# Entry of the even layer: who adds the squares of the norm, and in which order the next weights, the token store and the gate weights are issued

### What does this kernel compute?

```python
def merge(ssd_y, gdn_o, z, dtype):                     # end of the first block
    y = jnp.concatenate([ssd_out_norm(...), gdn_out_norm(...)], axis=-1)
    return rms_norm(y.astype(dtype) @ w_out, post_w)
h_lat = h_lat + gate_l[:, None] * merge(ssd_l, gdn_l, z_l, h_lat.dtype)
...
hn = rmsnorm(h, e_norm[j])                             # even layer: mean of h*h over 2048 features
u = hn @ e_w_in[j]                                     # split into q, f, v, z, x, g
```

### Which lines change?

The squares go to the row block's own `mixed` tile instead of a ring of four, so ScalarE no longer waits for adds. VectorE does the 15 adds behind its loop over the row blocks, GpSimd none. ScalarE splits the high parts of 8 more chunks before it waits for the sum, VectorE their low parts between and behind the adds. SyncE loads these 8 chunks ahead of the store of `h`, and `wr` and `wi` wait for the last add. TensorE does 12 of the 16 steps of `f1` before the sum, where it did none.

```diff
@@ MixedInput.act
-            if k >= 5:
-                act.wait_ge(self.added, k - 4)
-            act.activation(self.total if k == 0 else self.y_ring[k % 4], self.h[:, k, :], ACT.Square).then_inc(self.sq_set, 1)
+            act.activation(self.total if k == 0 else self.mixed[k], self.h[:, k, :], ACT.Square).then_inc(self.sq_set, 1)
+        proj.split_high(act, self.base + 3 * proj.ring)
         act.wait_ge(self.sums_ready, 1)
-        act.wait_ge(self.u_set, KD)
@@ MixedInput.dve
         low(KD - 1)
+        for k in range(1, KD):
+            if k == KD // 2:
+                proj.split_low(dve, self.base + 2 * proj.ring + 4)
+            dve.wait_ge(self.sq_set, k + 1)
+            if k > 1:
+                dve.wait_ge(self.added, k - 1)
+            dve.tensor_tensor(self.total, self.total, self.mixed[k], ALU.add).then_inc(self.added, 1)
+        proj.split_low(dve, self.base + 3 * proj.ring)
         dve.wait_ge(self.inv_set, 1)
-
-    def pool(self, pool):
-        for k in range(1, KD):
-            pool.wait_ge(self.sq_set, k + 1)
-            if k > 1:
-                pool.wait_ge(self.added, k - 1)
-            pool.tensor_tensor(self.total, self.total, self.y_ring[k % 4], ALU.add).then_inc(self.added, 1)
@@ even_stage, sync
             proj.sp_upto(sp, KD * plan.LEAD)
+            proj.load_weights(sp, norm.base + 3 * proj.ring)
             sp.wait_ge(norm.h_set, KD)
             sp.dma_start(h_dram.rearrange("b p t -> p b t"), h[:]).then_inc(h_kept, 16)
+            sp.wait_ge(norm.added, KD - 1)
             sp.dma_start(wr[:], a["b_w_r_2"].rearrange("l n c d -> c (l n) d")).then_inc(w_lru_in, 16)
@@ even_stage, tensor
             proj.pe_upto(pe, KD * (plan.LEAD + 3))
+            proj.pe_steps(pe, KD - 4)
             norm.pe_sums(pe)
-            proj.pe_steps(pe, KD // 2)
+            proj.pe_steps(pe, 4)
             pe.wait_ge(norm.inv_set, 1)
@@ even_stage, gpsimd
-            norm.pool(pool)
```

### What does the profiler show before the change?

One profiled execution on the slowest core, in us unless ns is written; L12 is line 12 of the kernel. 1 busy time (PEld: TensorE's weight loads), 2 busy tenths in 40 slices (PEclk: granted clock), 3 DMA queues, 4 the chain that ended last, 5 costly groups with the idle time before them and its releaser, 6 DMA issues. The chain is left out here.

```text
span 4107.8 us, 51248 instructions
## 1 busy us (share of the span) xinstructions
PE 3696.2 (90%) x20224; PEld 3008.7 (73%) x20224; DVE 1970.2 (48%) x3034; ACT 1525.9 (37%) x2526; POOL 422.9 (10%) x327
## 2 busy tenths in 40 slices
PE   7799999899647679889999889997999999979998
PEld 2278888687545568778888768785799878867786
DVE  6644444464566633645555553435543344434454
ACT  1332222244445343355555632324222343432232
POOL 1000000042221000211101140000000000004011
PEclk9999999999878789899999999998999999989999
DMA  9642222223233253143322153326776677654322
GB/s 371 235 133 83 89 85 84 88 55 103 95 96 86 65 163 95 61 120 90 95 83 85 49 174 95 93 80 83 108 116 117 112 97 92 104 83 129 97 88 87
DMA packets 585211, 437.70 MB, mean 107 GB/s; under 512 B 63542, under 2 KB 519682, under 8 KB 583712
## 3 DMA queue, kind: packets, MB, share of 16 engines
q1 hardware_dynamic: 578080, 414.88, 41.5%
q10 hardware_dynamic: 6048, 19.14, 1.2%
q0 software_dynamic: 864, 0.67, 0.1%
HBM read 381.31 MB, written 53.26 MB: 106 GB/s over the span
## 5 line engine op out<-in xcount | busy, mean ns | idle before, releaser
L1766 PE MATMUL ev_acc<-ev_u_hi,ev_w_hi 128*128 128x512 f32 x896 | 374.0, 417 | 44.1 <-DVE ev_u_lo L2550 19.5
L3560 PE MATMUL ta_acc<-ta_x_hi,ta_w_hi 128*128 128x512 f32 x1024 | 403.7, 394 | 10.3 <-DVE ta_x_lo L3701 8.2
L3670 DVE TENSOR_TENSOR ta_w_lo<-ta_w,ta_w_hi 128x512 fp32r<-128x512 f32 x272 | 212.0, 784 | 401.3 <-ACT ta_w_hi L3588 399.8
L3561 PE MATMUL ta_acc<-ta_x_lo,ta_w_hi 128*128 128x512 f32 x1024 | 401.0, 392 | 0.0
L3562 PE MATMUL ta_acc<-ta_x_hi,ta_w_lo 128*128 128x512 f32 x1024 | 400.6, 391 | 0.0
L1789 DVE TENSOR_TENSOR od_w_lo<-od_w,od_w_hi 128x512 fp32r<-128x512 f32 x260 | 177.9, 695 | 416.4 <-ACT od_w_hi L1782 415.6
L1767 PE MATMUL ev_acc<-ev_u_lo,ev_w_hi 128*128 128x512 f32 x896 | 359.3, 401 | 0.0
L1768 PE MATMUL ev_acc<-ev_u_hi,ev_w_lo 128*128 128x512 f32 x896 | 358.9, 401 | 0.0
L3588 ACT ACTIVATE ta_w_hi<-ta_w 128x512 fp32r<-128x512 f32 x272 | 171.2, 631 | 499.0 <-PE ta_acc L3562 468.5
L1766 PE MATMUL od_acc<-od_u_hi,od_w_hi 128*128 128x512 f32 x784 | 318.7, 407 | 26.2 <-DVE od_u_lo L2425 21.6
L1789 DVE TENSOR_TENSOR ev_w_lo<-ev_w,ev_w_hi 128x512 fp32r<-128x512 f32 x256 | 179.2, 720 | 320.8 <-ACT ev_w_hi L1782 320.2
(11 more groups left out here) (610 smaller groups left out, 7894.8 us busy)
## 6 DMA issues: line engine op xcount, KB each, us to landing
od_w<-in_o_w_in_dram SPq DMA_DIRECT2D x260, 256.0 KB, 7.0
mod_w<-in_w_ada_dram SPq DMA_DIRECT2D x12, 4096.0 KB, 20.6
ev_w<-in_e_w_in_dram SPq DMA_DIRECT2D x192, 256.0 KB, 2.9
p_w<-in_w_in_dram SPq DMA_DIRECT2D x72, 512.0 KB, 3.8
ta_w<-in_ple_gate_w_dram SPq DMA_DIRECT2D x128, 256.0 KB, 2.7
z_w<-in_w_in_dram SPq DMA_DIRECT2D x64, 256.0 KB, 3.0
ev_w<-in_w_out_dram SPq DMA_DIRECT2D x64, 256.0 KB, 2.8
ta_w<-in_e_w_out_dram SPq DMA_DIRECT2D x64, 256.0 KB, 2.7
```

The source lines that it names most:

```text
L1766: pe.matmul(out, hi, self.x_hi[:, k, :], start=first, stop=False)
L3560: pe.matmul(bank, hi, hi_x[:, k, :], start=(k == 0), stop=False)
L3561: pe.matmul(bank, hi, lo_x[:, k, :], start=False, stop=False)
L3670: dve.tensor_tensor(w_lo[m % RING][:], w[m % RING][:], w_hi[m % RING][:].bitcast(F32), ALU.subtract).then_inc(lo_set, 1)
```

### How fast was the old version?

| what | before |
|---|---|
| median of 3 runs | 4106.32 us (4105.79 to 4108.87) |
| profiled execution, its own time | 4109.55 us |
| its span | 4107.8 us |
| TensorE busy | 3696.2 us (90%) |
| VectorE busy | 1970.2 us (48%) |
| ScalarE busy | 1525.9 us (37%) |
| GpSimd busy | 422.9 us (10%) |
| row blocks and three jobs abreast | 1689 to 1751 us |
| 1686 to 1740: TensorE waited for the rows' low parts (L2565) | 11.2 us in 5 waits, the longest (the first) 5.1 |
| 1692 to 1706: granted clock of TensorE | 0.50 |
| 1712 to 1726: granted clock of TensorE | 1.00 |

### Did it help?

The kernel needs nearly the same time, 0.26% less.

| | before | after |
|---|---|---|
| median of 10 runs | 4106.35 us (4102.8 to 4109.08) | 4094.49 us (4089.88 to 4104.64) |
| ratio after / before, 95% interval | | 0.9974 [0.9965, 0.9983] |
| profiled execution, its own time | 4109.55 us | 4098.37 us |
| its span | 4107.8 us | 4095.0 us |
| TensorE waited for the rows' low parts (L2563, L2565 before), 1686 to 1740 | 11.2 us in 5 waits | 6.1 us in 4 waits, the first 5.1 |

The change is worth 11.9 us, 0.29%, by the medians. The ratio in the table is that of the means (4106.17 and 4095.53 us), which differ by 10.6 us, 0.26%. As stages ahead of it do not take the same time in every execution, times in the stretch are counted from now on from TensorE's first matmul on a row block of `h` (1692.91 us before, 1688.14 after), and called "at +x".

The account below looks back on a forecast made before the run. TensorE sets the pace, held up by VectorE's low parts, half clock, late weights and the first head's start. Gains of 6.7 + 7.6 + 2.2 + about 0.4, less about 6, make 11 us: forecast 4096 us, range 4090 to 4102.

Parts of the forecast that it names:

- the stretched loop: VectorE's row-block loop, 52 us long: low parts take 1.78 us beside a GpSimd add, 0.74 without; should lose some 14 us.
- what TensorE gets from it: Three jobs abreast: about 3 us at first blocks, 2.01 at the twelfth, about 1.7 of half clock; end near 1744, not 1750.8.
- a possible loss of 1 us: Of the 11 us gained, a longer half clock on TensorE may take 1 us.
- the weight wait: TensorE's next job: weights come ahead of the token store, so the 7.57 us wait goes, with about 2 us of half clock.
- The sum's 15 adds: VectorE's adds, about 0.72 us each with four weight splits between, end near 1744.5, hidden behind three chunks of the next job.
- what is given back: Before the first head: late weights behind the gate weights make a 9 us pause where 3.67 was; about 6 us given back.
- The sum: At the first scores: 6.7 + 7.6 + 2.2 + about 0.4 gained, less about 6 given back: 11 us; scores near 1766, not 1777.23.

### Why was the prediction right in its sum and off in two of its terms?

**The main cause.** Of the 11.9 us that the change gains (4106.35 to 4094.49), the move of the 15 adds away from the row-block loop alone brings 11.4: with only that part, the kernel took 4096.36 us against 4107.81 (by the means of these runs it brings 10.6 of 12.9). Before, an instruction of VectorE that met an add of GpSimd took 1.78 us instead of 0.74, and the loop over 16 row blocks ended 48.3 us after TensorE's first matmul on them; after, it ends at 34.9 us. With the adds given back to GpSimd but started behind the loop, the time stayed down too (4098.21 us), so it is their overlap with VectorE's row-block loop that cost, and not who adds.

The Trainium skill, "SBUF — State Buffer", section "Who interferes with whom", says that a VectorE instruction with two SBUF inputs contends with a GpSimd instruction that reads SBUF, and that the order of issue decides which of the two blocks. The traces here agree: in a kernel with the new order of loads and steps, and GpSimd still adding beside the loop, a low part that began 0.56 us into an add took 1.77 us, while an instruction that had begun 0.05 us ahead of the same add took 0.69.

**Right: the stretched loop.** The prediction said that the loop loses some 14 us; it lost 13.4.

**Too small: what TensorE gets from it.** The prediction gave 6.7 us up to the end of the three jobs abreast: 3 at the first blocks, 2.0 of a wait at the twelfth block, 1.7 of half clock behind that. It was 9.0 us in the first profile (58.0 to 49.0 us after the first matmul), and 7.1 in a second profile of the same kernel; with the adds alone moved it was 7.7, with the adds on GpSimd behind the loop 7.8. The waits came as forecast: the fourth block starts 5.9 us after that matmul instead of 9.0, and the later wait is gone. What was left out is the clock at the first blocks, which the prediction named only as a possible loss of 1 us. Before, the granted clock stood at 0.50 (1.2 GHz) over the first 13 us with waits between the matmuls; after, with the waits down to 0.28 to 0.35 us, the stretch from 6 to 14 us ran at 1.00 (2.4 GHz). In the second profile that stretch had only 0.74, the three jobs ended 1.9 us later, and so did the first scores start. So 2 of the 9.0 us came and went between two executions of one kernel, and what the prediction missed lastingly is 0.4 to 1.1 us.

**Right: the weight wait.** The prediction took away the wait of 7.57 us for the weights of the next job, and about 2 us of half clock behind it. The wait is gone, and of that job's 14 us (1759.48 to 1773.56) some 12.1 are left, the sum not counted. The sum's 15 adds on VectorE are hidden, as forecast: they end 48.9 us after TensorE's first matmul on the row blocks, and TensorE takes the sum at 57.3.

**Wrong in its reason and too dear: what is given back.** The prediction let the first head wait for weights that land late behind the gate weights, a pause of 9 us in place of 3.67; it booked about 6 us for this, where its own two pauses differ by 5.3. The pause was 7.84 us, so 4.2 us were given back, and no load ended it. The gate weights' issues, 3.98 and 6.70 us long before, took 0.37 and 0.58 us once they came 15 us behind the token store, and ScalarE found the next weights landed when it came to split them: no wait stands before its last row here. The pause is a chain that starts at the sum. ScalarE, and then VectorE, in the kernel after:

```profile
1746.53 0.69 ACT L2537 ACTIVATE ev_inv<-ev_misc_bank,ev_eps 128x512 f32<-128x512 f32 x1 [8.53 <-PE ev_misc_bank L2592]
1747.25 0.63 ACT L2539 ACTIVATE ev_inv<-ev_inv 128x512 f32<-128x512 f32 x1
1747.90 1.28 ACT L1804 ACT_TABLE_LOAD   x1
1749.19 0.63 ACT L1804 ACTIVATE ev_sn<-ev_sn 128x512 f32<-128x512 f32 x1
1749.73 0.61 ACT L1805 ACTIVATE ev_sn<-ev_sn 128x512 f32<-128x512 f32 x1
1750.36 1.28 ACT L1801 ACT_TABLE_LOAD   x1
1751.66 0.63 ACT L1801 ACTIVATE ev_q_in<-ev_q_in 128x512 f32<-128x512 f32 x1
1752.19 2.17 ACT L1782 ACTIVATE ev_w_hi<-ev_w 128x512 fp32r<-128x512 f32 x4
```

```profile
1752.84 2.50 DVE L1789 TENSOR_TENSOR ev_w_lo<-ev_w,ev_w_hi 128x512 fp32r<-128x512 f32 x4 [1.23 <-ACT ev_w_hi L1782]
1755.25 0.68 DVE L1829 TENSOR_TENSOR ev_sn<-ev_acc,ev_inv 128x512 f32<-128x512 f32 x1
...
1756.97 0.48 DVE L3025 TENSOR_SCALAR ev_sn<-ev_sn,ev_rest 128x512 f32<-128x512 f32 x1
```

Logarithm and exponential for the norm, two table loads with three activations, four weight splits; then VectorE's splits and, behind them in its order, the evacuation of `f1` and the rows for the first scores. From the sum to the first scores it is 12.1 us, in the kernel after as in the one with only the new order of loads and steps. While `f1` had its weights late, most of this ran beside `f1`; now only four of its steps lie behind the sum. The prediction had named the two table loads and the four splits, but took the late landing for the cause; they were a part of it. The Trainium skill, "ScalarE: Activation LUTs", section "What ACT_TABLE_LOAD costs", gives about 1283 ns for the load itself; the rows agree with 1.28 us.

**The sum.** Forecast were 11 us at the first scores; 14.9 and 13.0 were measured in two profiles, and 11.9 and 11.8 in time. The time landed close to the forecast (4094.49 us against 4096) with one term too small and one too dear. Both errors made the gain at the first scores larger than forecast, by 2 to 4 us, so that the times agree within 1.5 us is in part luck: the ten executions of the kernel after lie between 4089.88 and 4104.64 us. With both parts the first scores come 1.9 to 3.8 us earlier than with the adds alone (71.3 and 69.4 us after the first row-block matmul against 73.2), but the times, 4096.05 and 4096.36 us in the same series (means 4095.40 and 4097.70), do not tell them apart. Whether the load order adds anything to the end once the adds are moved stays open. Alone, it is worth 5.5 us (4107.81 to 4102.35). The two parts overlap: an earlier VectorE also brings the token store forward by 12 us and the weights queued behind it by 9, which with the adds alone moved cut the wait of 7.57 us to 4.82.

### What carries over to other kernels?

Where a side engine's instructions stretch those of the engine that feeds TensorE, compare the same instruction beside it and without it before counting the side work as free: here 15 "free" adds cost 13 us of VectorE and 11 us of the kernel, while with the same adds in a stretch where VectorE has slack, on either engine, the kernel was at least 9.6 us faster. When a late load is moved forward, look up what ran in its shadow, because that is the next wait: here a chain of 12.1 us from the sum to the first scores left 7.84 us uncovered. And a gain of a few us from one profile should be read beside a second one of the same kernel, as the part of the span behind the first scores, which the change leaves alone, lay between 2328.0 and 2337.4 us in six profiles.

### What did the runs show of the hardware?

- The two issues of the gate weights took 4.01 and 6.68 us right behind the issue of the 4 MB store, with only the new order of loads and steps, and 0.37 and 0.58 us when 13.3 us had passed since it, with only the adds moved. The store landed 13.8 us after its issue in both. The loads and their order in the queue were the same, so the price lay in how soon they followed the store; from issue to landing they took 15.2 and 13.0 us in the first case and 4.1 and 5.5 us in the second.
- The same kernel had a granted clock of 1.00 in one execution and of 0.74 in the next over the same 8 us of its work, with VectorE's instructions at the same distances, and the end of its three jobs moved by 1.9 us with it. One profile is no measure of a term that hangs on the clock.
